# Sample attention: the keys of a page turned as two halves of 64 tokens, each half copied by one engine

**Trace summary.** The page is one execution under the profiler, slowest core; times in us unless marked ns, Lnnn a source line. Parts: engine busy times, 40 slices in busy tenths (PEclk is TensorE's granted clock), DMA queues, the critical chain, the costliest instruction groups (busy, mean ns, idle before and its releaser), DMA issues. The chain is left out here.

```text
span 2102.9 us, 33268 instructions
## 1 busy us (share of the span) xinstructions
PE 1892.0 (90%) x12569; PEld 1585.7 (75%) x12569; DVE 1199.2 (57%) x2370; ACT 682.5 (32%) x1373; POOL 262.6 (12%) x302
## 2 busy tenths in 40 slices
PE   5999999985479886998999699899999999999997
PEld 5888899885167774566544278899989999999996
DVE  3275478999756646764333266455555444455546
ACT  5332257562424322553322044311112122121113
POOL 4324333120210102001123200000000000000000
PEclk9999999997679987999999899999999999999999
DMA  5224322110110004403899472111111111121102
GB/s 150 72 67 120 100 71 72 40 31 10 51 42 2 2 2 149 158 1 118 276 324 323 128 258 83 57 64 41 41 41 41 41 46 46 41 68 43 41 31 85
DMA packets 121979, 177.33 MB, mean 84 GB/s; under 512 B 33256, under 2 KB 73833, under 8 KB 121692
## 3 DMA queue, kind: packets, MB, share of 16 engines
q1 hardware_dynamic: 104476, 118.05, 17.5%
q0 software_dynamic: 17344, 57.16, 8.7%
HBM read 156.64 MB, written 18.01 MB: 83 GB/s over the span
## 5 line engine op out<-in xcount | busy, mean ns | idle before, releaser
L2561 PE MATMUL banks<-front_h_hi,front_w_hi 128*128 128x364 f32 (+2 forms) x744 | 257.8, 347 | 23.8 <-POOL front_w_lo L627 9.9
L2561 PE MATMUL banks<-h_hi,ml_up_hi 128*128 128x364 f32 (+1 forms) x768 | 253.8, 331 | 1.8 <-DVE h_lo L2752 1.8
L2562 PE MATMUL banks<-h_lo,ml_up_hi 128*128 128x364 f32 (+1 forms) x768 | 253.7, 330 | 0.0
L2563 PE MATMUL banks<-h_hi,ml_up_lo 128*128 128x364 f32 (+1 forms) x768 | 253.5, 330 | 0.0
L2563 PE MATMUL banks<-front_h_hi,front_w_lo 128*128 128x364 f32 (+2 forms) x744 | 250.1, 336 | 0.0
L2562 PE MATMUL banks<-front_h_lo,front_w_hi 128*128 128x364 f32 (+2 forms) x744 | 249.9, 336 | 0.0
L2989 DVE TENSOR_TENSOR x<-x,banks 128x512 f32<-128x512 f32 x256 | 175.9, 687 | 126.1 <-PE banks L2563 125.8
L2561 PE MATMUL banks<-ml_down_hi,ml_hid_hi 128*128 128x512 f32 x512 | 199.9, 390 | 2.5 <-DVE ml_hid_lo L2967 2.5
L2562 PE MATMUL banks<-ml_down_lo,ml_hid_hi 128*128 128x512 f32 x512 | 200.0, 391 | 0.0
L2563 PE MATMUL banks<-ml_down_hi,ml_hid_lo 128*128 128x512 f32 x512 | 199.9, 390 | 0.0
L296 DVE TENSOR_SCALAR_CACHE_REDUCE work<-arena,work 128x384 bf16<-128x384 f32 (+5 forms) x194 | 176.1, 957 | 1.0 <-issue 0.3
(11 more groups left out here) (457 smaller groups left out, 3396.5 us busy)
## 6 DMA issues: line engine op xcount, KB each, us to landing
upper<-in_cache_k SPq DMA_DIRECT2D x128, 256.0 KB, 3.9
upper<-in_cache_v POOLq DMA_DIRECT2D x112, 256.0 KB, 4.5
arena<-in_w_up SPq DMA_DIRECT2D x32, 512.0 KB, 4.1
arena<-in_w_down SPq DMA_DIRECT2D x32, 512.0 KB, 5.2
work<-in_w_in POOLq DMA_DIRECT2D x30, 512.0 KB, 4.6
op_raw<-in_w_out SPq DMA_DIRECT2D x24, 512.0 KB, 3.7
arena<-in_x_prompt SPq DMA_DIRECT2D x8, 512.0 KB, 5.1
upper<-in_cache_v SPq DMA_DIRECT2D x16, 256.0 KB, 4.5
```

Of the source, the lines that this page charges most:

```text
L2561: pe.matmul(out, lh, rh, start=start, stop=False)
L2562: pe.matmul(out, lh, rl, start=False, stop=False)
L2563: return pe.matmul(out, ll, rh, start=False, stop=stop)
```

**Timings so far.**

| | before |
|---|---|
| median of 3 runs | 2107.72 us (2103.62 to 2108.52) |
| profiled execution, its own time | 2104.93 us |
| its span in the profile | 2102.9 us |
| TensorE matmul / weight load busy | 90% / 75% of the span |
| VectorE / ScalarE / GpSimd busy | 57% / 32% / 12% |
| turning of keys (L2357), first to last start | 976.0 to 1149.9 us |
| in 1060 to 1120 us: TensorE busy, DMA share, transfer rate | 55.89 of 60 us, 0.93, 318 GB/s |
| granted TensorE clock there | 0.97 of full speed |

**Reference program.**

```python
k_past = cache_k[l][page_table].reshape(bs, past, N_HEADS_ATT, HEAD_DIM_ATT)
v_past = cache_v[l][page_table].reshape(bs, past, N_HEADS_ATT, HEAD_DIM_ATT)
...
s = jnp.einsum('bqhd,bqkhd->bhqk', q, kg, preferred_element_type=f32) * (HEAD_DIM_ATT ** -0.5)
s = jnp.where(valid[:, None], s, -jnp.inf)
p = jax.nn.softmax(s, axis=-1)
o = jnp.einsum('bhqk,bqkhd->bqhd', p.astype(vg.dtype), vg, preferred_element_type=f32)
```

**Modification.** Each transpose of 128 tokens x 128 columns becomes two, of 64 tokens each: one reads SBUF rows 0 to 63, the other rows 64 to 127. The halves go to different banks, and a bank now holds one half of 8 blocks instead of 4 whole blocks. ScalarE copies the banks of the first half, VectorE those of the second; a copy reads a whole bank and writes runs of 64 elements, every other one. The signal to the copies comes twice a turn instead of four times, after two banks each, and TensorE waits for both engines before it writes a pair of banks again. The bytes loaded, the products and the rest are the same.

```diff
--- before.py
+++ after.py
@@ -2319,6 +2319,7 @@
      p_kept, v_used, out, out_kept, o_turned, laid) = (k.sem("sa_" + n) for n in names)
     loads = k.stream.units
     PG = NCH + 1
+    halves = slice(0, HALF), slice(HALF, P)
 
     with nc.Block() as block:
         @block.sync
@@ -2350,12 +2351,17 @@
 
             def turn(n):
                 pe.wait_ge(kl[n % KV_RING], 64 * (n // KV_RING + 1))
-                for p in range(4):
+                for two in range(2):
                     if n:
-                        pe.wait_ge((kept_a, kept_v)[p % 2], 2 * (n - 1) + p // 2 + 1)
-                    for j in range(4):
-                        last = pe.transpose(k.psum[p][:, j * PAGE:(j + 1) * PAGE], kp[n % KV_RING][:, j, p * P:(p + 1) * P], k.c["ident"])
-                    last.then_inc(k_turned, 1)
+                        pe.wait_ge(kept_a, 2 * (n - 1) + two + 1)
+                        pe.wait_ge(kept_v, 2 * (n - 1) + two + 1)
+                    for p in (2 * two, 2 * two + 1):
+                        for j in range(4):
+                            for half, rows in enumerate(halves):
+                                at = ((p % 2) * 4 + j) * HALF
+                                last = pe.transpose(k.psum[2 * two + half][:, at:at + HALF], kp[n % KV_RING][rows, j, p * P:(p + 1) * P],
+                                                    k.c["ident"][rows, rows])
+                    last.then_inc(k_turned, 2)
 
             def mask_product(it, bank, at, w):
                 pe.matmul(bank[:, 0:w], k.b["sel_at"][0:NS, it * P:(it + 1) * P], k.maskS[0:NS, at:at + w], start=True, stop=False,
@@ -2460,12 +2466,13 @@
                 values_step(IT - 1, c)
             turn_output(IT - 1)
 
-        def keep_keys(eng, copy, mine, sem, n):
-            for p in mine:
-                eng.wait_ge(k_turned, 4 * n + p + 1)
+        def keep_keys(eng, copy, half, sem, n):
+            for two in range(2):
+                eng.wait_ge(k_turned, 4 * n + 2 * two + 2)
                 if n >= 4:
                     eng.wait_ge(qk, n // 2 - 1)
-                copy(kts[n % 4][:, p, :], k.psum[p][:, :]).then_inc(sem, 1)
+                kept = kts[n % 4][:, 2 * two:2 * two + 2, :].rearrange("p a (j n) -> p (a j) n", n=PAGE)[:, :, half * HALF:(half + 1) * HALF]
+                copy(kept, k.psum[2 * two + half].rearrange("p (a n) -> p a n", n=HALF)).then_inc(sem, 1)
 
         @block.scalar
         def _(act):
@@ -2480,17 +2487,17 @@
                 w = 512 if c < NCH else NS
                 act.copy(S[it % 2][:, c * 512:c * 512 + w], k.psum[4 + i % 2][:, 0:w]).then_inc(copied, 1)
 
-            keep_keys(act, act.copy, (0, 2), kept_a, 0)
-            keep_keys(act, act.copy, (0, 2), kept_a, 1)
+            keep_keys(act, act.copy, 0, kept_a, 0)
+            keep_keys(act, act.copy, 0, kept_a, 1)
             for m in range(PAIRS_ALL):
                 it, c = m // NCH, m % NCH
                 if m + 1 < PAIRS_ALL:
-                    keep_keys(act, act.copy, (0, 2), kept_a, 2 * m + 2)
+                    keep_keys(act, act.copy, 0, kept_a, 2 * m + 2)
                 scores_out(it, c)
                 if c == NCH - 1:
                     scores_out(it, NCH)
                 if m + 1 < PAIRS_ALL:
-                    keep_keys(act, act.copy, (0, 2), kept_a, 2 * m + 3)
+                    keep_keys(act, act.copy, 0, kept_a, 2 * m + 3)
                 if c == NCH - 1:
                     act.wait_ge(maxed, it + 1)
                     act.activation(S[it % 2], S[it % 2], ACT.Exp, bias=stat[:, 0, it:it + 1], accum_out=stat[:, 1, it:it + 1]).then_inc(exped, 1)
@@ -2537,13 +2544,13 @@
                         dve.wait_ge(o_turned, it)
                     dve.tensor_scalar(osb, k.psum[6][:, :], stat[:, 2, it:it + 1], None, ALU.mult).then_inc(out_kept, 1)
 
-            keep_keys(dve, dve.tensor_copy, (1, 3), kept_v, 0)
-            keep_keys(dve, dve.tensor_copy, (1, 3), kept_v, 1)
+            keep_keys(dve, dve.tensor_copy, 1, kept_v, 0)
+            keep_keys(dve, dve.tensor_copy, 1, kept_v, 1)
             for m in range(PAIRS_ALL):
                 it, c = m // NCH, m % NCH
                 if m + 1 < PAIRS_ALL:
-                    keep_keys(dve, dve.tensor_copy, (1, 3), kept_v, 2 * m + 2)
-                    keep_keys(dve, dve.tensor_copy, (1, 3), kept_v, 2 * m + 3)
+                    keep_keys(dve, dve.tensor_copy, 1, kept_v, 2 * m + 2)
+                    keep_keys(dve, dve.tensor_copy, 1, kept_v, 2 * m + 3)
                 if it:
                     values_step(it - 1, c)
                 if c == NCH - 1:
```

**After the run.** New time over old: 0.9964, so close to no change.

| | before | after |
|---|---|---|
| median of 9 runs | 2106.82 us | 2097.28 us |
| lowest to highest | 2102.59 to 2108.52 | 2095.42 to 2103.19 |
| ratio, with its 95% interval | 1 | 0.9964 (0.9952 to 0.9975) |
| profiled execution, span | 2102.9 us | 2095.2 us |

The kernel became faster by 0.36%, about 7.6 us by the ratio. The forecast was no change, at 2109 us, and its range began at 2099.

What follows compares the result with a forecast made beforehand. The prediction took TensorE to set the pace in sample attention, through the length of 32 turns. Its sum, 32 x (-0.05 to +0.1), was around +1 us, so it forecast no change: 2109 us, range 2099 to 2122.

Steps and rivals of the forecast that it cites:

- Loads for the two row halves don't run side by side, 0.055 us more for each.: In a turn of keys on TensorE, 32 weight loads at 0.055 us make 1.76 us, equal to 16 steps of 0.11.
- the sum: Over the 32 turns of sample attention: 32 x (-0.05 to +0.1), around +1 us for the kernel.
- Quarter-array products go at 0.03 us each, so the number of instructions is no limit.: In a turn on TensorE, the 32 smaller transposes are not limited by instruction count, as quarter-array products go at 0.03 us.
- Eight 64-row transposes in a row took 0.069 us each; if alternating halves go no faster, 2120 us.: Strongest way to slower: a turn takes 2.2 us plus latency, 32 turns give +12 us; chance of slower 0.28.
- The copies keep their size and add nothing.: After each half turn, one 0.69 us copy per half on each engine frees its banks before the next turn; nothing added.
- TensorE sets the pace.: In 172 us of sample attention TensorE waits only 2.9 us for keys, so its turn length counts, 32 times.
- The way to faster: Loads of the two halves overlap: 0.04 us a transpose saves 15 us, part held back by transfers; chance of faster 0.18.

**Why the prediction was wrong.**

**The main cause of the outcome.** A turn of the keys became 0.70 us shorter on TensorE, 1.91 to 1.21 us, because neighbouring transposes lie on different halves of the array and their weight loads and their moving data run side by side. A full transpose came every 0.11 us; half transposes come every 0.062 us on one half of the array, and two at a time when the halves alternate. 32 turns make 22 us; the kernel became faster by 7.6 us (0.36%), since the stream of pages could not follow: with the pages cut to 16 of 128 rows the same change was worth 15.9 us. With the same 32 half transposes, but eight of one half in a row, a turn took 1.63 us and the kernel was at 0.9983 (0.9968 to 0.9997) of the time before, against 0.9964 (0.9952 to 0.9975).

**"Loads for the two row halves don't run side by side, 0.055 us more for each."** This is the step that failed: the sum took 32 loads at 0.055 us, 1.76 us a turn, and so no gain, where the turn without its last latency measured 1.21 - 0.22 = 0.99 us. The sum came to about +1 us for the kernel; 7.6 us less were measured. Two things were wrong in the step. The first is that loads do run side by side. The rate was read from two loads that took 0.19 us and four that took 0.30, in the prompt attention. The right reading was in the same trace. In the timeline of the kernel before, a window that ends before the pair is over still counts two loads, so both began at once:

```profile
902.20 0.19 PEld L2166 LDWEIGHTS banks<-work 64*128 64x128 f32 x2
```

And a single load of the whole array for an ordinary float32 product of this kind takes the same time, in the groups of the kernel before by form (busy us, then the mean ns of one):

```profile
L1721 PEld LDWEIGHTS banks<-upper 128*128 128x128 f32 x32 | 3.9, 192 | 0.0
```

So 0.19 us is the length of one such load, and not of two, one after the other. The four in 0.30 us were two pairs, 0.11 us apart. The Trainium skill, "TensorEngine Tiling (Array Packing)", Key Properties, says that different tiles can execute their weight loads and matmuls in parallel. The trace after agrees: two loads inside the same 0.14 us, and two matmuls inside the same 0.27.

The second is that 0.11 us is the step of loads for ordinary float32 products, and loads for transposes come faster. Eight loads in a row on one half of the array, in the timeline of the kernel before, first for products and then for transposes:

```profile
795.66 0.96 PEld L1721 LDWEIGHTS banks<-upper 64*128 64x128 f32 x8 [0.17 <-issue]
...
1331.90 0.57 PEld L2648 LDWEIGHTS banks<-arena 64*128 64x128 f32 x8 [0.23 <-issue]
```

That is (0.96 - 0.19) / 7 = 0.11 us apart for products, and (0.57 - 0.14) / 7 = 0.061 for transposes. Both corrections are needed. Pairs every 0.11 us would have left the turn as it was, 16 x 0.11 = 1.76 us, and single half transposes every 0.062 us would have made it longer, 32 x 0.062 = 2.0 us. Pairs every 0.062 us make 16 x 0.062 = 0.99 us, and that is what was measured.

**"Quarter-array products go at 0.03 us each, so the number of instructions is no limit."** This held, and it was the better model: those products also alternate between halves, and the half transposes came out at 0.032 us, the same rate. It was used only to clear the count of instructions, when it also spoke against the 0.055.

**"Eight 64-row transposes in a row took 0.069 us each; if alternating halves go no faster, 2120 us."** The rate was about right for one half of the array (0.062 measured), the condition did not hold. Even with the halves in blocks the kernel took 2101 us, because TensorE overlaps the end of one block with the start of the next.

**"The copies keep their size and add nothing."** Their size held: 0.69 us on VectorE and 0.59 on ScalarE, as before. The coarser signals alone, under the full transposes of before, gave a ratio of 1.0012 (1.0002 to 1.0023). So they carry none of the gain, and may cost a small part of it.

**"TensorE sets the pace."** Right only with the turns of before, and by a thin margin. The 2.9 us of waits for keys that it was read from were the same waits counted twice, 1.8 us at the weight loads and 1.1 at the matmuls, and the 4.2 us of waits for values were left out. TensorE's matmuls waited 1.1 us for keys in the stage; the shorter turns raised it to 5.9 us, the wait for values from 4.2 to 8.7 us, and the clock sank to 0.93 and 0.94 in stretches where it had been 1.00. With the pages cut to 16 of 128 rows in both kernels the same change was worth 15.9 us, where with full pages it was worth 7.6. So the bytes took about 8 us of the gain, a difference that the intervals leave uncertain by some 5 us. The clock's own part was not isolated: it is in those 8, for with light pages it stood at 1.00 from 1020 us on. It can be most of them: over the 166 us from 984 to 1150 the granted clock was 0.95 and had been 0.99, and 0.04 x 166 = 6.6 us is an estimate of the most that this cost. About 6 of the 22 us do not come even with light pages. In the first four pairs the shorter turns gained nothing even with light pages (30.93 us with the old turns, 31.32 with the new), and the queue of the keys issued page after page at 1.08 us each, 8.7 us for a pair. That this queue is the limit there is read from the traces (with light pages, at 31 GB/s, TensorE still waited 4.7 us for keys); no run changed it.

**The way to faster** was named, as 15 us saved and a part of it held back by the transfers. The mechanism was the right one, and its 0.04 us for a transpose was still too long, but it was given 18 in 100. The measured 2097.28 us lies 1.7 us under the range.

**What to carry to other kernels.**

Before a rate is taken from a group of overlapping instructions, look at single starts, in a window too narrow for a second pair, and at the length of one such instruction alone: if a lone load takes as long as two, the two ran side by side. And take the rate from the same kind of instruction: loads for products and loads for transposes came at different steps here. Where small transposes can be laid on two halves of the array, with a bank for each, let them alternate; blocks of one half lost part of the overlap here (1.63 us a turn against 1.21). And when the engine that sets the pace is within a few per cent of the memory stream, as here (eight turns in 52.85 us with the stream, 52.40 without its bytes), price the saving twice, by the engine and by the stream (here bytes in one stretch, and the issue of transfers in another), and expect the smaller.

**What the runs showed of the hardware.**

- Transposes of 64 x 128 float32 on one half of the array came every 0.062 us; alternating between the halves they came two in 0.062 us, both loads of a pair within a few thousandths of a us.
- With blocks of eight, TensorE ran the head of the next block (other half) beside the tail of the one before, over several transposes, without any change of order in the program. The turn then took 1.63 us, where 32 x 0.062 would be 2.0.
- A weight load of 128 columns took 0.14 us for a float32 transpose and 0.19 us for an ordinary float32 product. In a row on one half of the array they came every 0.061 and every 0.11 us.
- Where TensorE had waits of 2 to 3 us in a stage that had been dense, the granted clock of whole stretches was 0.93 and 0.94 and no longer 1.00, and a block of products that had always taken 3.65 us took 5.08 us right behind such a wait.
- SyncE issued the pages, picked by a page table, every 1.08 us, and every 1.07 us when each was an eighth as large.
